# Last four scan steps in two halves of levels, level sums by additions, and eight buffers for the first modulation weights

## What was changed

The first eight modulation blocks get a buffer each (three in the ring, five in memory that is free then), and their loads wait for nothing; x is loaded after five of them in place of three. VectorE's two small row operations move from before the sum to behind its third block, and the norm of the rows from behind the sixth block to behind the seventh. The loads of constants (`parameters`) now wait until the sum is done.

In steps 8 to 11 of the scan, scores, masks and queries are done in a near half (levels 0 to 3) and a far half (levels 4 to 6 and the diagonal), each with a semaphore of its own; GpSimd splits its keys where a step belongs to the second tile. In all rounds the sum over levels is three additions of halves in place of one reduction. The filler matmuls ahead of rounds 14 and 15 go from 8 to 4 each, and two groups at the start change by one.

```diff
-MOD_UNITS = 2 * FIRST_MOD
+MOD_UNITS = RING
...
+        def first_weights(m):
+            return [ring[:, 0, :], ring[:, 1, :], ring[:, 2, :], work[:, 0:2048], work[:, 2048:4096], g_rows,
+                    values_gates, ft[:, 1024:3072]][m]
...
-        BUSY = {0: 12, 4: 4, 12: 11, 14: 8, 15: 8}
+        SINGLE = 8
+        NS = NA - SINGLE
+        BUSY = {0: 12, 4: 4, 12: 11, 14: 4, 15: 4}
...
-            mod_unit(0)
-            mod_unit(1)
+            for m in range(3):
+                mod_unit(m)
             (the rows of b_mod and norm_g)
-            mod_unit(2)
+            mod_unit(3)
+            mod_unit(4)
             (x)
-            for u in range(RING, MOD_UNITS):
-                mod_unit(u)
+            for m in range(5, KD):
+                mod_unit(m)
...
             def parameters():
+                sp.wait_ge(s_macc, KD)
...
# GpSimd, keys
-                        pool.wait_ge(s_sc, l * NR + rounds_before(i))
+                        if i > SINGLE:
+                            pool.wait_ge(s_sca, l * NS + i - SINGLE)
+                        else:
+                            pool.wait_ge(s_sc, l * NR + rounds_before(i))
...
+                    if i > SINGLE and t == 1:
+                        nc.gpsimd.tensor_tensor(kv[:, 1:4, :], ev[:, 1:4, :], key[:, None, :].to_broadcast([P, 3, P]),
+                                                ALU.mult).then_inc(s_ka, 1)
+                        pool.wait_ge(s_sc, l * NR + rounds_before(i))
+                        nc.gpsimd.tensor_tensor(kv[:, 4, :], ev[:, 4, :], key, ALU.mult).then_inc(s_ke, 1)
...
# VectorE
             for m in range(KD):
...
+                if m == 2:
+                    selectors()
-                if m == 5:
+                if m == 6:
                     norm_rows(0)
...
+                def queries_near(i):
+                    kind, n, t = ARGS[i]
+                    dve.wait_ge(s_exp, NA * l + i + 1)
+                    dve.wait_ge(s_sca, NS * l + i - SINGLE)
+                    v.tensor_tensor(q_buf[:, 0:512]..., e_buf[:, 0:512]..., q_block(kind, n, t)..., ALU.mult).then_inc(s_qa, 1)
+
+                def queries_far(i):
+                    dve.wait_ge(s_sc, NR * l + rounds_before(i))
+                    far, rest = slice(4, 7 + t), slice(t + POOL_LEVELS, t + N_LEVELS)
+                    v.tensor_tensor(q_buf...[:, far, :], ev[:, far, :], q_block(kind, n, t)..., ALU.mult)
+                    v.tensor_tensor(k_buf...[:, rest, :], ev[:, rest, :], k_block(kind, n, t)..., ALU.mult).then_inc(s_qe, 1)
+
+                def mask_near(r):
+                    dve.wait_ge(s_sca, NS * l + ROUNDS[r][0] - SINGLE + 1)
+                    dve.wait_ge(s_psum, NR * l + r)
+                    v.tensor_tensor(p_buf[:, 0:512], banks(6), tb[:, B_MASK:B_MASK + 512], ALU.mult).then_inc(s_maska, 1)
+
+                def mask_far(r):
+                    dve.wait_ge(s_sc, NR * l + r + 1)
+                    v.tensor_tensor(p_buf[:, 512:1024], banks(7), tb[:, B_MASK + 512:B_MASK + 1024], ALU.mult) \
+                        .then_inc(s_mask, 1)
...
                 def reduce(r):
...
-                    v.tensor_reduce(p_sum[:, (r % 2) * P:(r % 2) * P + P], p_buf.rearrange("p (v n) -> p n v", n=P),
-                                    AX.X, ALU.add).then_inc(s_psum, 1)
+                    ch.link(v.tensor_tensor(p_buf[:, 0:512], p_buf[:, 0:512], p_buf[:, 512:1024], ALU.add))
+                    ch.link(v.tensor_tensor(p_buf[:, 0:256], p_buf[:, 0:256], p_buf[:, 256:512], ALU.add))
+                    v.tensor_tensor(p_sum[:, (r % 2) * P:(r % 2) * P + P], p_buf[:, 0:P], p_buf[:, P:2 * P],
+                                    ALU.add).then_inc(s_psum, 1)
...
                     for r in mine:
-                        mask(r)
-                        if r == mine[-1] and i + 1 < NA:
-                            queries(i + 1)
+                        if i >= SINGLE:
+                            mask_near(r)
+                            if i + 1 < NA:
+                                queries_near(i + 1)
+                            mask_far(r)
+                            if i + 1 < NA:
+                                queries_far(i + 1)
+                        else:
+                            mask(r)
+                            if r == mine[-1]:
+                                queries(i + 1)
                         reduce(r)
...
# TensorE
+                def single_scores(r):
+                    if i > SINGLE:
+                        pe.wait_ge(s_qa, (NS - 1) * l + i - SINGLE)
+                        pe.wait_ge(s_maska, NS * l + i - SINGLE)
+                    else:
+                        pe.wait_ge(s_qe, NA * l + i + 1)
+                        pe.wait_ge(s_mask, NR * l + r)
+                    if t == 0:
+                        pe.wait_ge(s_ke, NA * l + i + 1)
+                        for v in range(3):
+                            level(v)
+                    else:
+                        pe.wait_ge(s_ka, 2 * l + (i - SINGLE) // 2 + 1)
+                        for v in range(3):
+                            level(v)
+                        if cross_before(r) > 0:
+                            pe.wait_ge(s_px, NX * l + cross_before(r))
+                        t_.matmul(banks(2)[:, 0:P], k_cross, qv[:, 0, :], start=True, stop=True)
+                        pe.wait_ge(s_qe, NA * l + i + 1)
+                        pe.wait_ge(s_ke, NA * l + i + 1)
+                    level(3).then_inc(s_sca, 1)
+                    pe.wait_ge(s_qe, NA * l + i + 1)
+                    pe.wait_ge(s_mask, NR * l + r)
+                    for v in range(4, N_LEVELS):
+                        level(v)
+                    t_.matmul(banks(6, 2)[:, 7 * P:8 * P], k_block(kind, n, t), q_block(kind, n, t), start=True,
+                              stop=True).then_inc(s_sc, 1)
```

More of the change, by code:

```diff
@@ L157, in program @@
         g_rows = carve(2048)
-        v_g, gate_g = carve(1024), carve(1024)
+        values_gates = carve(2048)
+        v_g, gate_g = values_gates[:, 0:1024], values_gates[:, 1024:2048]
         misc, sk_swap = carve(544), carve(256)
@@ L272, in program @@
         s_sc = sem("scan_scores")
+        s_sca = sem("scan_scores_near")
+        s_qa = sem("q_decayed_near")
+        s_ka = sem("k_decayed_near")
+        s_maska = sem("scan_masked_near")
         s_mask = sem("scan_masked")
@@ L308, in program @@
         s_out = sem("out_written")
+        s_first = [sem(f"first_weights_{i}") for i in range(KD - RING)]
         def w_src(ap, col, width, k0, blocks=4):
@@ L549, in mod_unit @@
             def mod_unit(m):
-                u = Unit(m - MOD_UNITS)
-                load(sp, u, [(ring[:, u.slot, h * D:h * D + D], a["w_mod"][0][m * P:m * P + P, h * D:h * D + D])
-                             for h in range(2)])
+                for h in range(2):
+                    sp.dma_start(first_weights(m)[:, h * D:h * D + D],
+                                 a["w_mod"][0][m * P:m * P + P, h * D:h * D + D]) \
+                        .then_inc(s_unit[m] if m < RING else s_first[m - RING], 16)
             sp.dma_start(c_rows[:], a["c"].rearrange("b (k p) -> (b k) p", p=P)).then_inc(s_c, 16)
             sp.dma_start(tf[:], a["table_f32"][:, 0:P]).then_inc(s_const, 16)
-            mod_unit(0)
-            mod_unit(1)
+            for m in range(3):
+                mod_unit(m)
             sp.dma_start(rows[0:24, :], a["b_mod"].rearrange("l (c n) -> (l c) n", n=N)).then_inc(s_rows, 16)
             sp.dma_start(rows[24:40, :], a["norm_g"].rearrange("l i (h n) -> (l i h) n", n=N)).then_inc(s_rows, 16)
-            mod_unit(2)
+            mod_unit(3)
+            mod_unit(4)
             sp.dma_start(x.rearrange("p (t d) -> p t d", d=D), a["x"].rearrange("b (t p) d -> (b p) t d", p=P)) \
                 .then_inc(s_xin, 16)
-            for u in range(RING, MOD_UNITS):
-                mod_unit(u)
+            for m in range(5, KD):
+                mod_unit(m)
             def parameters():
+                sp.wait_ge(s_macc, KD)
                 sp.dma_start(tb[:], a["table_bf16"]).then_inc(s_par, 16)
@@ L680, in _ @@
                         nc.gpsimd.tensor_tensor(k_cross, ev[:, 7, :], key, ALU.mult)
-                    nc.gpsimd.tensor_tensor(kv[:, t:t + POOL_LEVELS, :], ev[:, t:t + POOL_LEVELS, :],
-                                            key[:, None, :].to_broadcast([P, POOL_LEVELS, P]), ALU.mult) \
-                        .then_inc(s_ke, 1)
+                    if i > SINGLE and t == 1:
[4 more added lines that the diff above has]
+                    else:
+                        nc.gpsimd.tensor_tensor(kv[:, t:t + POOL_LEVELS, :], ev[:, t:t + POOL_LEVELS, :],
+                                                key[:, None, :].to_broadcast([P, POOL_LEVELS, P]), ALU.mult) \
+                            .then_inc(s_ke, 1)
                 pool.wait_ge(s_heads, 2 * l + 2)
@@ L1314, in ff, with selectors @@
```

(64 more changed lines are left out.)

## The program it belongs to

```python
mod = jnp.einsum('bd,lde->lbe', jax.nn.silu(c), w_mod) + b_mod[:, None, :]
for l in range(DEPTH):                       # DEPTH = 2
    sh_a, sc_a, g_a, sh_f, sc_f, g_f = jnp.split(mod[l][:, None, :], N_MOD, axis=-1)
    h = rms_norm(x, norm_g[l, 0]) * (1.0 + sc_a) + sh_a
    y = token_mix(h, ...)                    # holds two scans, over 4 heads each
    ...
# in each scan, per chunk of the sequence
b = jnp.cumsum(ai, axis=-2)
decay = jnp.where(causal, jnp.exp(b[..., :, None, :] - b[..., None, :, :]), 0.0)
scores = jnp.einsum('bhtd,bhsd,bhtsd->bhts', qi, ki, decay)
o = jnp.einsum('bhts,bhse->bhte', scores, vi) + ...   # and the carried state
```

## Where the time went without the edit

| | |
|---|---|
| median of 3 runs | 1982.69 us (1982.08 to 1986.1) |
| the profiled execution's own time | 1981.03 us |
| its span | 1979.3 us |
| TensorE busy | 1896.9 us (96%) |
| VectorE busy | 1621.5 us (82%) |
| ScalarE busy | 1173.1 us (59%) |
| GpSimd busy | 117.1 us (6%) |
| chain that ended last, by engine | PE 81%, DVE 11%, issue 3%, ACT 3%, DMA 1% |

### Its profile

One profiled execution on the slowest core, in us unless ns is written; L12 is line 12 of the kernel. 1 busy time (PEld: TensorE's weight loads), 2 busy tenths in 40 slices (PEclk: granted clock), 3 DMA queues, 4 the chain that ended last, 5 costly groups with the idle time before them and its releaser, 6 DMA issues.

```text
span 1979.3 us, 25266 instructions
## 1 busy us (share of the span) xinstructions
PE 1896.9 (96%) x9066; PEld 1533.2 (77%) x9088; DVE 1621.5 (82%) x1419; ACT 1173.1 (59%) x1046; POOL 117.1 (6%) x137
## 2 busy tenths in 40 slices
PE   4999999999999999989899999999999999999997
PEld 3787777688877677867588888888888888888885
DVE  5865898677777756897798989989899898998987
ACT  2755353343347554443576767767677676776775
POOL 1200120011102000210000000000000000000000
PEclk9999999999999999999999999999999999999999
DMA  9963232578867642215499999999999999999993
GB/s 331 341 242 117 85 103 90 191 262 306 299 212 236 233 144 95 98 66 183 164 365 344 355 360 347 369 342 357 359 347 371 340 357 359 346 371 345 359 367 147
DMA packets 237608, 529.56 MB, mean 268 GB/s; under 512 B 13102, under 2 KB 37847, under 8 KB 237544
## 3 DMA queue, kind: packets, MB, share of 16 engines
q1 hardware_dynamic: 224328, 480.69, 68.1%
q0 software_dynamic: 13216, 48.01, 6.9%
HBM read 526.56 MB, written 2.10 MB: 267 GB/s over the span
## 4 chain that ended last, share of the span: by engine, by line
PE 81%; DVE 11%; issue 3%; ACT 3%; DMA 1%; DVEq 0%; SPq 0%; ACTq 0%
PE ps L2292 30%; PE ps L423 22%; PE ps L2307 13%; PE ps L2137 3%; PE ps L1908 3%; DVE mem L1169 2%; DVE w_lo L360 1%; DVE w_lo L393 1%; PE ps L2261 1%; PE ps L2315 1%; PE ps L2278 1%; ACT w_hi L356 1%; DMA ring<-in_w_mod_dram 1%; DVE mem L1495 1%; ACT w_hi L389 0%
## 5 line engine op out<-in xcount | busy, mean ns | idle before, releaser
L360 DVE TENSOR_TENSOR w_lo<-ring,w_hi 128x2048 fp32r<-128x2048 f32 x168 | 384.7, 2290 | 65.7 <-ACT w_hi L356 65.0
L356 ACT ACTIVATE w_hi<-ring 128x2048 fp32r<-128x2048 f32 x168 | 322.3, 1919 | 180.5 <-PE ps L2292 129.9
L360 DVE TENSOR_TENSOR w_lo<-mem,w_hi 128x2048 fp32r<-128x2048 f32 x168 | 383.3, 2289 | 36.7 <-ACT w_hi L356 35.7
L356 ACT ACTIVATE w_hi<-mem 128x2048 fp32r<-128x2048 f32 x168 | 321.6, 1919 | 95.5 <-PE ps L2292 56.3
L2292 PE MATMUL ps<-w_hi,x_hi 128*128 128x512 f32 x896 | 356.5, 398 | 4.2 <-DVE w_lo L360 2.1
L2292 PE MATMUL ps<-w_hi,x_lo 128*128 128x512 f32 x896 | 349.7, 390 | 0.0
L2292 PE MATMUL ps<-w_lo,x_hi 128*128 128x512 f32 x896 | 348.8, 389 | 0.0
L423 PE MATMUL ps<-w_hi,x_hi 128*128 128x512 f32 (+1 forms) x816 | 327.3, 401 | 8.7 <-DVE x_lo L1548 4.4
L423 PE MATMUL ps<-w_hi,x_lo 128*128 128x512 f32 (+1 forms) x816 | 317.2, 389 | 0.0
L423 PE MATMUL ps<-w_lo,x_hi 128*128 128x512 f32 (+1 forms) x816 | 316.9, 388 | 0.0
L393 DVE TENSOR_TENSOR w_lo<-ring,w_hi 128x2048 fp32r<-128x2048 f32 (+1 forms) x113 | 253.8, 2251 | 69.2 <-ACT w_hi L389 69.0
(11 more groups left out here) (303 smaller groups left out, 2141.8 us busy)
## 6 DMA issues: line engine op xcount, KB each, us to landing
ring<-in_moe_w_up_dram SPq DMA_DIRECT2D x111, 1024.0 KB, 6.9
mem<-in_moe_w_gate_dram SPq DMA_DIRECT2D x110, 1024.0 KB, 6.2
mem<-in_moe_w_down_dram SPq DMA_DIRECT2D x57, 1024.0 KB, 5.9
ring<-in_moe_w_down_dram SPq DMA_DIRECT2D x55, 1024.0 KB, 6.0
mem<-in_w_mod_dram POOLq DMA_DIRECT2D x80, 512.0 KB, 5.7
ring<-in_w_in_dram SPq DMA_DIRECT2D x68, 512.0 KB, 5.3
ring<-in_w_merge_dram SPq DMA_DIRECT2D x48, 512.0 KB, 4.4
ring<-in_w_branch_dram SPq DMA_DIRECT2D x24, 512.0 KB, 4.2
```

Source lines behind the costliest of these rows:

```text
L356: nc.scalar.activation(w_hi[:, u.half, :], moe_ring[u.slot], ACT.Copy).then_inc(s_hi, 1)
L360: nc.vector.tensor_tensor(w_lo[:, u.half, :], moe_ring[u.slot], w_hi[:, u.half, :].bitcast(F32), ALU.subtract).then_inc(s_lo, 1)
```

## Expected

The prediction took the chain of waits as the bound, with both changed places on it: 1982.7 us less 3.2 us at the start and 6.6 us in both layers' scans gives 1972.9 us, stated as 1973, range 1968 to 1980.

## On the chip

About level: a run takes 0.42% less time than it did.

The kernel after took 1975.36 us (median of 5 runs, 1973.66 to 1977.92) against 1985.31 us for the kernel before in the same series (5 runs, 1982.08 to 1987.65). The ratio on record is 0.9958, 95% interval 0.9947 to 0.9968: 8.3 us faster, 6.4 to 10.5. The two medians lie 9.9 us apart, inside that interval; the text uses the 8.3.

The account below looks back on a forecast made before the run.

Parts of the forecast that it names:

- A split step is paced by VectorE: Last four scan steps of each layer: halves let scores overlap VectorE, which becomes the limit; 3.3 us a layer, 6.6 us off.
- The sum over levels hides in the first eight steps: First eight scan steps: the reduction is not on the chain there, so changing it brings little.
- The start gives 3.2 us: First modulation blocks: eight buffers queue all loads at once, so the sum ends near 31 to 32 us; 3.2 us off.
- The strongest way to the other side: Split steps: TensorE's clock falls, additions and GpSimd's keys hold each other up; both scans lose 4 us, 1988 us; slower 0.07.

## Review

### Why the prediction was right in its total, and where a step missed

The main cause: the scan became shorter, because in its last four steps scores overlap masks and queries and because the sum over levels takes less of VectorE in all steps, and these savings reached the end. From the first mask to the last sum the scans of layers 0 and 1 went from 110.0 and 109.0 us to 106.1 and 106.0 us, 6.9 us for both, and the change to the scan alone, with the start as before, made the kernel 8.5 us faster, the same as the whole change within its interval (8.3 us, 6.4 to 10.5).

- *A split step is paced by VectorE, and the last four steps take 16.5 us instead of 19.9 us, 3.3 us a layer and 6.6 us for both.* Right in kind, too large in size: 4.9 us came. In both layers the last four steps, which the change splits into two halves, took 17.0 us from their first mask to the end of the last sum; before they took 19.9 us in layer 0 and 19.0 us in layer 1. The prediction took layer 0 for both, and there the clock had fallen (0.80 from 292 to 300 us), while in layer 1's last steps it was 1.00. The missing half microsecond against 16.5 us is in VectorE's near queries, which took 0.69 us in one step and 0.90 and 1.40 us in two. GpSimd worked on keys beside all three, beside the one of 1.40 us on four levels and beside the one of 0.69 us on one level, so that GpSimd is the reason is argued, not shown. The Trainium skill's page "GPSIMD Engine Reference", section 1, says that GpSimd shares its SBUF interfaces with VectorE and that a VectorE instruction with two SBUF inputs contends; the 1.40 us agrees, while the 0.69 us shows none of it.
- *The sum over levels hides in the first eight steps, so its change brings little there.* This step missed 1.0 us a layer. From a layer's first mask to the first mask of the last four steps took 89.0 to 89.1 us in every kernel with the three additions and 90.0 to 90.1 us in every kernel with the one reduction. In the last four steps the sum is a cost of its own as well: with the halves but the old reduction they took 18.2 us, with the additions 17.0 us.
- *The start gives 3.2 us: the last block lands near 27 us and the sum ends at 31 to 32 us.* This step failed. With a buffer for each block and the two row operations moved back VectorE began 4.3 us earlier (7.36 us against 11.68), but its waits between products grew from 4.0 to 7.9 us, the seventh block came only at 28.66 us, and the sum ended at 35.06 us against 35.42. The 8.27 us that the prediction read as a wait for one load are the time from that load's issue to its landing; VectorE itself stood idle for 0.35 us ahead of the product that used it. The prediction took the wait for a free buffer for the limit and did not count what else would come through the same queues: the 1 MB of x, ahead of the fourth block before, now stands ahead of the sixth, and the next stage's weights, issued from 14.57 us on in place of 26.92 us, moved with the last blocks. In the first 30 us 337 GB/s moved against 306 before, and from 5 to 25 us the DMA share had been 0.95 to 1.04 already. That these loads held up the last blocks is read from the traces; no run moved them. The start alone measured 1.8 us (0 to 3.6); on top of the scan it added nothing measurable. What it won early was gone by the scan's first mask, which starts at 204.3 and 203.9 us in the two traces with the new start and at 202.8 to 205.7 us in six with the old one. The clock shows where it went: from 119 to 133 us it was at 0.76 in both new ones and at 0.88 to 1.00 in the six old ones, and from the gates' first product (119 to 123 us) to the scan's first mask took 84.8 us in the two new ones (mean clock from 119 to 204 us 0.96), 83.1 to 83.2 us in three old ones (0.98) and 81.5 to 81.6 us in the other three (1.00). Whether the new start makes the clock fall there was not tried.
- *The strongest way to the other side: fewer fillers let the clock fall in the split steps.* It did not come. In layer 0 the clock from 292 to 300 us rose from 0.80 to 1.00, where TensorE's wait of 2.83 us became two of half a microsecond; fewer fillers were not tried by themselves. The prediction gave the clock no part in the gain, and it has one. Each half of the change alone shortened the scans (by 3.6 us in all with the three additions, 2.4 us with the split into halves), but the products behind the scan then ran in part at half clock and the stretches there grew by 1.8 and 3.2 us, and in the time only 1.8 and 1.0 us showed, neither clear of no change. Eight filler matmuls in the 2.18 us wait ahead of these products brought the two to 5.6 and 3.6 us. The whole change has the same wait and no such fillers, and behind layer 0's scan its clock stayed at 1.00, as in the kernel before; nothing in the change secures that, and why it stayed is not shown. Behind layer 1's scan it fell in both (to 0.61 from 873 to 876 us after), so there nothing was won or lost; the fillers were not tried on the whole change.

The Trainium skill's page "TensorE: Matmul & The Clock Gate", part 1, says that TensorE's clock is gated down by default and that activity releases it; the rows agree where fillers were added: with the additions alone, matmuls of 512 columns start 0.43 us apart soon after the wait, and 0.23 us apart when fillers bridged it, which fits the levels of 1.2 and 2.4 GHz. In the whole change they start 0.23 us apart after the same wait without fillers.

That the total came close (8.3 us where 9.7 were forecast) is in part luck: the last four steps gave 4.9 us of their 6.6 and the start nothing measurable of its 3.2, while the first eight steps gave 2.0 us that were put at little, and the clock held behind layer 0's scan. Left open: 6.7 us of the 8.3 are in the stretches from the first mask to the mixer's last residual; the rest is within the interval and has no place in one trace.

### What to carry to other kernels

When two engines take turns in a serial loop, cutting the work in halves lets them overlap, and the engine with the larger sum becomes the pace; then shortening that engine's other work, here the sum over levels, starts to pay. A saving ahead of a TensorE stretch is safe only if the clock holds where the saving lands, so look at the granted clock of the stretch behind the change; where TensorE is the pace, filler matmuls in the wait ahead of it are worth a try (here in one of 2.18 us). A change that is to make several stages shorter is best read stage by stage: a total that fits can hide steps that miss in both directions. More buffers bring loads forward only as far as the queues have room: add up the bytes that must land by then before counting the wait for a buffer as gain, and count as gain only what the engine itself stands idle.

### What the runs showed of the hardware

The sum over levels reads with a step of 128 elements, and it took longer than a sum over neighbours. The lines of two reductions of 1,024 elements a partition in the kernel before (source line, operation, shortest, median and longest ns): L1513 sums over the eight levels, elements 512 bytes apart, and L1521 sums runs of 128 neighbours:

```profile
L1513 DVE TENSOR_REDUCE mem<-mem x32: 1890/1955/2009, 204.1 to 872.6; 128x128 f32<-128x1024 f32 x32
...
L1521 DVE TENSOR_REDUCE ssq<-mem x4: 1220/1220/1220, 278.1 to 878.5; 128x8 f32<-128x1024 f32 x4
```

The three additions, which read neighbours, take 0.68, 0.42 and 0.29 us for the same sum as L1513. The Trainium skill's page "SBUF — State Buffer", section "Door 1: The DMA port swizzle", says that SBUF is read in lines of 16 bytes and that crossing to a new line at each access costs; 1.955 us against 1.22 us agrees, though the two reductions also differ in how many results they write.

A fall of TensorE's clock can sit at another place when an earlier stretch gets shorter: in layer 0 it sat at 292 to 300 us before and behind the scan with the three additions alone (0.79 from 316 to 324 us), where the stretch behind the scan took 70.6 us against 69.0. It cost nothing where VectorE was the pace: with the split into halves, the old reduction and fillers, layer 0's scan took 108.3 us with the clock at 0.81 from 292 to 300 us, and as much without fillers, where it was 1.00.
